# Norm roots taken on columns of tokens, and both attention key heads in one projection unit

## The diff under test

A new class `Root` makes the factor per token. The sums of squares are taken with the squares as the stationary operand and one column of ones as the moving one, four products of 128 x 128 x 1 for each tile of squares, so that a token's sum stands at one partition in one of four columns; partial sums of several tiles stand in columns of their own and VectorE adds them. Scaling, square root and reciprocal work on 128 x 4. Then four products against the identity spread the columns over all partitions again as 128 x 512 in the same bank, and ScalarE copies them to `rstd`. The spread is put into the next unit's product, before its tile 3 (or between other products); the last norm reads it from PSUM. Tables of ScalarE are loaded as before.

The keys of both heads come in one unit: two loads take 64 columns of each head's weights from every tile, the product leaves head 0 at partitions 0 to 63 and head 1 at 64 to 127, and two transfers on GpSimd's queue copy each to the other half. The unit stands fifth among the now eleven early ones. In the mLSTM stage, taking a product out of PSUM is a step of its own ahead of the convolution, and one weight split of ScalarE goes ahead of the gates' exponential.

```diff
+class Root:
+    def pe_sums(self, pe, squares, part=0):
+        for j in range(TT):
+            c = part * TT + j
+            ins = p.nc.tensor.matmul(p.ps[:, self.bank, c:c + 1], squares[:, j * P:(j + 1) * P], p.ones[:, 0:1],
+                                     start=True, stop=True, skip_group_check=True)
+        return ins
+    def dve_parts(self, dve):
+        p.nc.vector.tensor_reduce(p.root[:, :], p.ps[:, self.bank, 0:TT * self.parts].rearrange(
+            "p (k j) -> p j k", j=TT), AX_X, ALU.add).then_inc(self.added.sem, 1)
+    def act_make(self, act):
+        src = p.ps[:, self.bank, 0:TT]
+        if self.parts > 1:
+            act.wait_ge(self.added.sem, self.added.at(1))
+            src = p.root[:, :]
+        a.activation(p.root[:, :], src, ACT.Copy, scale=1.0 / (DK * P), bias=EPS).then_inc(self.made.sem, 1)
+        act.wait_ge(self.made.sem, self.made.at(1))
+        a.activation(p.root[:, :], p.root[:, :], ACT.Sqrt).then_inc(self.made.sem, 1)
+    def dve_invert(self, dve):
+        dve.wait_ge(self.made.sem, self.made.at(2))
+        self.p.nc.vector.reciprocal(self.p.root[:, :], self.p.root[:, :]).then_inc(self.inverted.sem, 1)
+    def pe_spread(self, pe):
+        pe.wait_ge(self.inverted.sem, self.inverted.at(1))
+        for j in range(TT):
+            ins = p.nc.tensor.matmul(p.ps[:, self.bank, j * P:(j + 1) * P], p.root[:, j:j + 1].to_broadcast([P, P]),
+                                     p.ident[:, :], start=True, stop=True, skip_group_check=True)
+        ins.then_inc(self.spread.sem, 1)
+    def pe_product(self, pe, u, out, rh, rl):
+        def tile(k):
+            if k == 3:
+                self.pe_spread(pe)
+        p.product(pe, u, u % RAW, out, rh, rl, wait_tile=tile).then_inc(p.sig("w_used").sem, 1)
+    def act_keep(self, act, rstd):
+        act.wait_ge(self.spread.sem, self.spread.at(1))
+        self.p.nc.scalar.activation(rstd, self.p.ps[:, self.bank, :], ACT.Copy).then_inc(self.kept.sem, 1)
...
 class Norm:
     def act_root(self, act):
-        a.activation(self.rstd, ps[:, self.bank, :], ACT.Copy, scale=1.0 / (DK * P), bias=EPS).then_inc(self.ro.sem, 1)
-        act.wait_ge(self.ro.sem, self.ro.at(1))
-        a.activation(self.rstd, self.rstd, ACT.Sqrt).then_inc(self.ro.sem, 1)
+        self.root.act_make(act)
     def dve_root(self, dve):
-        dve.wait_ge(self.ro.sem, self.ro.at(2))
-        self.p.nc.vector.reciprocal(self.rstd, self.rstd).then_inc(self.rd.sem, 1)
-        dve.wait_ge(self.rd.sem, self.rd.at(1))
+        if self.root.parts > 1:
+            dve.wait_ge(self.ss.sem, self.ss.at(DK))
+            self.root.dve_parts(dve)
+        self.root.dve_invert(dve)
     def pe_sum(self, pe, k):
-        p.nc.tensor.matmul(p.ps[:, self.bank, :], p.ones[:, :], self.s2[:, k % 2, :], start=k == 0, stop=k == DK - 1
-                           ).then_inc(self.ss.sem, 1)
+        self.root.pe_sums(pe, self.s2[:, k % 2, :], k).then_inc(self.ss.sem, 1)
     def pe_total(self, pe):
-        p.nc.tensor.matmul(p.ps[:, self.bank, :], p.ones[:, :], self.total, start=True, stop=self.summed == DK
-                           ).then_inc(self.ss.sem, self.summed)
+        self.root.pe_sums(pe, self.total).then_inc(self.ss.sem, self.summed)
...
-EARLY = (30, 28, 29, 20, 21, 22, 23, 24, 25, 26, 27, 31)
+KEYS_AT = 28
+EARLY = (30, 20, 21, 22, KEYS_AT, 23, 24, 25, 26, 27, 31)
...
 EvenFront.sync
+            if EV_ORDER[n] == KEYS_AT:
+                for g, done in enumerate((self.first_keys, p.sig(f"w_loaded{slot}"))):
+                    c = slice(64 * g, 64 * g + 64)
+                    sp.dma_start(tiles(p.raw[:, slot, :])[:, :, c], tiles(w[KEYS_AT + g, :, :])[:, :, c]
+                                 ).then_inc(done.sem, 16)
+                continue
 EvenFront.gpsimd
+        pool.wait_ge(self.early_out.sem, self.early_out.at(EARLY.index(KEYS_AT) + 1))
+        for k in range(2):
+            have, want = slice(64 * k, 64 * k + 64), slice(64 - 64 * k, 128 - 64 * k)
+            pool.dma_start(b["kd"][want, k, 64:64 + T], b["kd"][have, k, 64:64 + T]).then_inc(self.keys_copied.sem, 16)
 EvenFront.tensor
+            if n == 1:
+                self.norm.root.pe_product(pe, u0 + 1, p.ps[:, self.EARLY_BANK[1], :], p.hh, p.hl)
+                continue
...
+        pe.wait_ge(self.keys_copied.sem, self.keys_copied.at(32))
 EvenFront.vector
-            elif i < 30:
-                ins = v.tensor_tensor(b["kd"][:, i - 28, 64:64 + T], ps, rstd, ALU.mult)
+            elif i == KEYS_AT:
+                for g in range(2):
+                    r = slice(64 * g, 64 * g + 64)
+                    ins = v.tensor_tensor(b["kd"][r, g, 64:64 + T], ps[r, :], rstd[r, :], ALU.mult)
...
 EvenSSD.tensor
-        t.matmul(p.ps[:, 3, :], p.ones[:, :], self.total, start=True, stop=True).then_inc(self.ss.sem, 1)
+        self.root.pe_sums(pe, self.total).then_inc(self.ss.sem, 1)
         pe.wait_ge(self.zl.sem, self.zl.at(DK))
-        for k in range(DK, 2 * DK):
+        pe.wait_ge(self.ov.sem, self.ov.at(DK - 1))
+        self.root.pe_product(pe, u0 + DK, p.ps[:, 6, :], p.hh, p.hl)
+        for k in range(DK + 1, 2 * DK):
...
 TopK.tensor
+        self.norm.root.pe_product(pe, u0 + 1, p.ps[:, 5, :], self.norm.hi, self.norm.lo)
-        for n in range(1, L):
+        for n in range(2, L):
...
 Ple.tensor
+                if 4 * j + q == 6:
+                    self.norm.root.pe_spread(pe)
...
         if self.final:
             self.last.pe_total(pe)
+            self.last.root.pe_spread(pe)
 Ple.vector
+            dve.wait_ge(self.last.root.spread.sem, self.last.root.spread.at(1))
             for k in range(DK):
                 v.scalar_tensor_tensor(out=p.x[:, k, :], in0=p.x[:, k, :], scalar=p.col(self.final, k),
-                                       in1=self.last.rstd, op0=ALU.mult, op1=ALU.mult).then_inc(self.fin.sem, 1)
+                                       in1=p.ps[:, self.last.bank, :], op0=ALU.mult, op1=ALU.mult
+                                       ).then_inc(self.fin.sem, 1)
...
 OddMixer.tensor
-            if j < 2:
+            if j == 0:
+                self.norm.root.pe_product(pe, h0, p.ps[:, 0, :], p.hh, p.hl)
+            elif j == 1:
                 p.product(pe, h0 + j, (h0 + j) % RAW, p.ps[:, j, :], p.hh, p.hl).then_inc(used.sem, 1)
 OddMixer.scalar
         split(0, 0)
+        self.norm.root.act_keep(act, self.norm.rstd)
+        split(0, 1)
         act.wait_ge(self.gin.sem, self.gin.at(1))
         a.activation(r["e1"], r["ab"], ACT.Exp, scale=-1.0).then_inc(self.gact.sem, 1)
         act.wait_ge(self.gin.sem, self.gin.at(2))
         a.activation(r["ln"], r["ab"], ACT.Ln).then_inc(self.gact.sem, 1)
-        split(0, 1)
 OddMixer.vector
+        take(0, 0)
         conv(0, 0)
+        take(0, 1)
         link(v.reciprocal(r["rc"], r["ab"]))
```

More of the change, by code:

```diff
@@ L128, in __init__ @@
         self.spare = sb("spare", [P, 1])
+        self.root = sb("root_cols", [P, TT])
         self.ps = ctx.enter_context(nc.psum_tensor("ps", [P, 8, 512], F32))
@@ L274, in start, with __init__, dve_wait @@
     ld.base += 16
+class Root:
+    def __init__(self, p, bank, parts=1):
+        self.p, self.bank, self.parts = p, bank, parts
+        counts = (("root_cols_made", 2), ("root_inverted", 1), ("root_spread", 1), ("root_kept", 1),
+                  ("root_parts_added", 1 if parts > 1 else 0))
+        self.made, self.inverted, self.spread, self.kept, self.added = (Mark(p.sig(n), k) for n, k in counts)
+    def pe_sums(self, pe, squares, part=0):
+        p = self.p
+        for j in range(TT):
[4 more added lines that the diff above has]
+    def dve_parts(self, dve):
+        p = self.p
+        p.nc.vector.tensor_reduce(p.root[:, :], p.ps[:, self.bank, 0:TT * self.parts].rearrange(
+            "p (k j) -> p j k", j=TT), AX_X, ALU.add).then_inc(self.added.sem, 1)
+    def act_make(self, act):
+        a, p = self.p.nc.scalar, self.p
+        src = p.ps[:, self.bank, 0:TT]
[9 more added lines that the diff above has]
+    def pe_spread(self, pe):
+        p = self.p
+        pe.wait_ge(self.inverted.sem, self.inverted.at(1))
[7 more added lines that the diff above has]
+                self.pe_spread(pe)
+        p = self.p
+        p.product(pe, u, u % RAW, out, rh, rl, wait_tile=tile).then_inc(p.sig("w_used").sem, 1)
+    def act_keep(self, act, rstd):
+        act.wait_ge(self.spread.sem, self.spread.at(1))
+        self.p.nc.scalar.activation(rstd, self.p.ps[:, self.bank, :], ACT.Copy).then_inc(self.kept.sem, 1)
+    def dve_wait(self, dve):
+        dve.wait_ge(self.kept.sem, self.kept.at(1))
@@ L283, in __init__ @@
         counts = (("norm_hi", DK if pair else 0), ("norm_lo", DK if pair else 0), ("squared", DK),
-                  ("sumsq", DK), ("root", 2), ("norm_rstd", 1), ("squares_added", self.summed - 1 if total is not None else 0))
-        self.nh, self.nl, self.sq, self.ss, self.ro, self.rd, self.sa = (Mark(p.sig(n), k) for n, k in counts)
```

(55 more changed lines are left out.)

## What the kernel has to compute

```python
def rmsnorm(x, g, eps=1e-6):
    xf = x.astype(F32)
    y = xf * lax.rsqrt(jnp.mean(xf * xf, axis=-1, keepdims=True) + eps)
    return (y * g.astype(F32)).astype(x.dtype)

def even_mixer(h, w_in, ...):
    proj = h @ w_in
    z, xbc, dt_raw, q, k, v = jnp.split(proj, [o1, o2, o3, o4, o5], axis=-1)
    y_ssm = mamba2_group(z, xbc, dt_raw, ...)      # ends in rmsnorm(y * silu(z), out_norm)
    y_att = swa_group(q, k, v, sinks)              # 16 query heads, 2 key heads of 64
    return jnp.concatenate([y_ssm, y_att], axis=-1) @ w_out

for i in range(DEPTH):
    h = rmsnorm(x, norm_mix[i])
    x = x + mixer(h)                               # even_mixer, then mlstm_mixer
    x = x + peer(rmsnorm(x, norm_ffn[i]), ...)
    gate = sigmoid(rmsnorm(x, norm_ple[i]) @ ple_gate[i])
    x = x + gate * (p[i] @ ple_w[i])
return rmsnorm(x, norm_final)
```

## The kernel as it stood

| | |
|---|---|
| time, median of three | 4248.63 us (4247.73 to 4251.1) |
| the profiled execution's own time | 4250.18 us |
| its span | 4248.7 us |
| TensorE matmul busy | 4185.4 us (99%) |
| TensorE weight load busy | 3421.3 us (81%) |
| VectorE busy | 2731.2 us (64%) |
| ScalarE busy | 2064.9 us (49%) |
| GpSimd busy | 1319.8 us (31%) |
| mean granted TensorE clock | 0.994 |
| chain that ended last | PE 83%, DVE 6%, ACT 5%, issue 4%, POOL 1% |

### Profiler output for the unedited kernel

The page is one execution under the profiler, slowest core; times in us unless marked ns, Lnnn a source line. Parts: engine busy times, 40 slices in busy tenths (PEclk is TensorE's granted clock), DMA queues, the critical chain, the costliest instruction groups (busy, mean ns, idle before and its releaser), DMA issues.

```text
span 4248.7 us, 61062 instructions
## 1 busy us (share of the span) xinstructions
PE 4185.4 (99%) x19171; PEld 3421.3 (81%) x19171; DVE 2731.2 (64%) x5672; ACT 2064.9 (49%) x4042; POOL 1319.8 (31%) x1648
## 2 busy tenths in 40 slices
PE   8998999999999999999999999999999999999998
PEld 6666888888888888888788888888888888888886
DVE  3647898777764444444777765997778744444445
ACT  3756333877763333333555553335777833333334
POOL 0311446877750000001200002457778710000001
PEclk9999999999999999999999999999999999999999
DMA  3112334555566565652222223335555575655542
GB/s 116 60 58 77 110 117 158 206 188 186 184 248 233 173 217 173 205 185 99 84 86 84 89 84 105 111 134 195 185 205 181 203 275 176 214 176 202 188 138 85
DMA packets 181372, 657.75 MB, mean 155 GB/s; under 512 B 17664, under 2 KB 17792, under 8 KB 176352
## 3 DMA queue, kind: packets, MB, share of 16 engines
q1 hardware_dynamic: 102960, 371.41, 25.7%
q0 software_dynamic: 41392, 217.39, 14.5%
q10 hardware_dynamic: 36864, 67.13, 4.3%
HBM read 511.09 MB, written 144.77 MB: 154 GB/s over the span
## 4 chain that ended last, share of the span: by engine, by line
PE 83%; DVE 6%; ACT 5%; issue 4%; POOL 1%; ACTq 0%; DVEq 0%; POOLq 0%
PE ps L185 76%; PE ps L1564 2%; ACT first_scaled L1583 2%; ACT w_hi L158 1%; DVE od_tmp L371 1%; POOL w_lo L171 1%; DVE w_lo L164 1%; PE ps L1147 1%; PE ps L874 1%; PE ps L1837 1%; ACT gelu L1074 0%; PE ps L2063 0%; PE ps L522 0%; PE ps L523 0%; DVE gate_group L1493 0%
## 5 line engine op out<-in xcount | busy, mean ns | idle before, releaser
L164 DVE TENSOR_TENSOR w_lo<-w_raw,w_hi 128x1024 fp32r<-128x1024 f32 x585 | 719.4, 1230 | 1050.2 <-ACT w_hi L158 1046.4
L158 ACT ACTIVATE w_hi<-w_raw 128x1024 fp32r<-128x1024 f32 x694 | 734.6, 1058 | 1096.9 <-PE ps L185 961.1
L185 PE MATMUL ps<-h_hi,w_hi 128*128 128x512 f32 x3080 | 1214.4, 394 | 20.6 <-DVE h_lo L314 10.7
L185 PE MATMUL ps<-h_hi,w_lo 128*128 128x512 f32 x3080 | 1201.2, 390 | 0.0
L185 PE MATMUL ps<-h_lo,w_hi 128*128 128x512 f32 x3080 | 1200.5, 390 | 0.0
L185 PE MATMUL ps<-y_hi,w_hi 128*128 128x512 f32 x2368 | 926.6, 391 | 2.4 <-POOL w_lo L171 1.7
L185 PE MATMUL ps<-y_hi,w_lo 128*128 128x512 f32 x2368 | 923.3, 390 | 0.0
L185 PE MATMUL ps<-y_lo,w_hi 128*128 128x512 f32 x2368 | 923.0, 390 | 0.0
L1545 POOL TENSOR_SCALAR second_hot<-iota,token_keys 128x128 fp32r<-128x128 f32 x1024 | 724.9, 722 | 0.0
L185 PEld LDWEIGHTS ps<-h_hi,w_hi 128*128 128x128 f32 x3080 | 579.2, 188 | 152.1 <-issue 22.5
L185 PEld LDWEIGHTS ps<-h_hi,w_lo 128*128 128x128 f32 x3080 | 578.9, 188 | 122.6
(11 more groups left out here) (347 smaller groups left out, 3529.3 us busy)
## 6 DMA issues: line engine op xcount, KB each, us to landing
w_raw<-in_u SPq DMA_DIRECT2D x256, 512.0 KB, 3.3
w_raw<-in_v SPq DMA_DIRECT2D x256, 512.0 KB, 3.3
gates<-gate_group POOLq DMA_DIRECT2D x36, 2048.0 KB, 7.9
acts<-gelu ACTq DMA_DIRECT2D x256, 256.0 KB, 2.1
gate_block<-gates POOLq DMA_DIRECT2D x32, 2048.0 KB, 18.0
gelu_block<-acts POOLq DMA_DIRECT2D x30, 2048.0 KB, 11.5
w_raw<-in_od_in SPq DMA_DIRECT2D x65, 512.0 KB, 3.3
w_raw<-in_ev_in SPq DMA_DIRECT2D x33, 512.0 KB, 3.3
```

Of the source, the lines that this page charges most:

```text
L158: self.nc.scalar.activation(self.wh[:, slot % SPL, :], self.raw[:, slot, :], ACT.Copy).then_inc(self.sig("w_hi_ready").sem, 1)
L164: self.nc.vector.tensor_tensor(self.wl[:, slot % SPL, :], self.raw[:, slot, :], self.wh[:, slot % SPL, :].bitcast(F32), ALU.subtract).then ...
L185: ins = self.nc.tensor.matmul(out, a[:, s, w], b[:, k, :], start=first and j == 0 and m == 0, stop=last and j == n - 1 and m == 2)
```

## On the chip

The edit hardly moved the run time (+0.39%).

The changed kernel takes 4266.09 us (median of 6 runs, 4264.0 to 4267.62) against 4248.83 us of the kernel before beside it: a ratio of 1.0039, 95% interval 1.0029 to 1.0049, 17.3 us slower. The profiled execution took 4264.0 us, the fastest of the six, so the two traces differ by less than the medians, 13.8 us of span (4262.5 against 4248.7).

A forecast was written before the change was run, and what follows sets the result against it. The prediction took the matrix engine to bound nearly all of the kernel, plus waits for a root at a few places. Terms: −5.5 + 5.2 + 0.8 + 0.5 − 2.5 = −1.5 us, giving 4247 us, range 4240 to 4253.

The forecast's parts named there:

- forecast of no change: Whole kernel: terms sum to −1.5 us, predicted 4247 us; chance of staying within 0.2% put at 0.82.
- the first norm at +0.8 us in all: First norm: sums cost some 0.9 us more and the spread 1.0, against the lost wait for the root: +0.8.
- +5.2 in five places: Out norm, two norm_ffn, two norm_ple: about +1.2 us each, less 0.8 us of covered waits in the expert stages.
- +0.5 ahead of the mLSTM: Before the mLSTM: root of 3.37 us leaves the chain, but spread and gates' exponential wait: +0.5 us.
- −2.5 at the end: Very end: bare reciprocal, 4.6 us with both 512-wide activations, gives way to small steps, low-clock spread, no copy: −2.5.
- second step: Embedding stages, among the five saturated places: added sums and spread on the matrix engine cost about +1.2 us each.
- One unit less: Before the attention: one projection unit of 24 products dropped, −5.5 us, and nothing else fills that stretch.
- strongest counter-case: Key unit's load in 256-byte pieces and later exponential each stall the matrix engine some 5 us: 4258 us; slower 0.06.

## Looking back

### Why the forecast of no change was wrong

**The main cause: in the first norm the one-column sums left the matrix engine at its low clock level.** The forecast priced those sums at the full rate, 1.03 us a tile, and the first norm at +0.8 us in all; it took the engine's rate for given. (By its own price eight sums make 1.4 us more, not the 0.9 in its sum; that is a small slip beside the miss.) The unit behind the root began 9.2 us later (42.1 against 32.93 us). In the kernel before, the first projection unit alternates three 512-column products with a 512-column sum, and the products reach 0.70 us for three by 22 us. In the changed kernel three products alternate with eight one-column passes, and up to 34 us they take 1.49 us and the sums 1.50, with the engine busy for the whole of 24 us. With the first norm's root alone put back as before, the kernel took 4256.1 us instead of 4266.1. And with eight further 512-column products put between the same one-column sums, whose result nobody reads, the engine came to its full rate at 18 us and the sums fell from 1.50 to 0.79 us. So it is not the sums' length at the full rate that costs: there they are shorter than the wide ones (0.79 against 0.86 us). It is the level that they leave the whole unit at, 24 products and the sums themselves.

The Trainium skill, "TensorE: Matmul & The Clock Gate", section "What's actually happening", says that the throttled state is the default and activity releases it. The trace agrees as far as both kernels begin at the low level; but in the changed kernel the engine was busy for all of 24 us and was not released. The Trainium skill, "TensorE: Matmul & The Clock Gate", section "Wait — 56ns, not 53.3ns?", puts the step of 512-column products at 426.7 ns cold and 215.7 ns warm; the trace's 0.43 us agrees, and its 0.227 us lies 5% above.

**The other roots cost more than was forecast, too.** The forecast had +3.2 us for the seven other norms together (+5.2 in five places, +0.5 ahead of the mLSTM, −2.5 at the end). With the key unit in both, the kernel with these seven roots took 4256.1 us and the one with all old roots 4243.0: +13.1 us. In the traces of the full change and of the kernel before, the difference grew by 13.6 us behind the first scores of the SSD: 5.0 in the two embedding stages, 1.7 ahead of the mLSTM's loop, 2.6 and 1.9 in the stretches that hold the out norm and the two expert stages' norms, 3.7 in the expert stages behind them, and −1.3 at the end.

**A second step failed in the two embedding stages.** The forecast had +1.2 us in each for sum and spread. Each became 2.5 us longer (from 11.9 to 14.4 us). The passes were sized well: the sum takes 0.79 us (1.03 forecast, 0.86 before), the spread 0.89 (1.0 forecast). What was missed is that the matrix engine now waits for the root in the middle of a unit, and that VectorE's small reciprocal had kept its old place behind a weight split. VectorE by time in the first of these stages of the changed kernel:

```profile
2018.64 1.23 DVE L165 TENSOR_TENSOR w_lo<-w_raw,w_hi 128x1024 fp32r<-128x1024 f32 x1 [5.96 <-ACT w_hi L159]
2019.78 0.17 DVE L314 RECIPROCAL root_cols<-root_cols 128x4 f32<-128x4 f32 x1
```

The columns were ready for it at 2017.7 us; the split that stands ahead waited for ScalarE until 2018.64. The matrix engine's waits for the columns in the changed kernel (us in all, times, longest); two of the three are the embedding stages', 1.1 us each:

```profile
PE ps L321 <- DVE root_cols L314: 3.2, 3, 1.1
```

With this reciprocal moved ahead of the split, in the kernel whose first norm was put back, 4256.1 us became 4253.9, the two waits were gone, and the stage took 13.0 us: 1.1 over the kernel before, about what the forecast had said. In the kernel before, the reciprocal of 3.35 us ended at 2020.15 us, behind the start of the gate's products at 2017.73, and cost nothing: only the taking out of those products needed it.

**The end gained half of what was forecast.** The forecast was −2.5 us for the bare reciprocal; in the traces the difference fell by 1.3 us there, from 15.1 to 13.8. The reciprocal went from 3.37 to 0.19 us, but at a granted clock of 0.53 and 0.50 the last sum took 1.82 us and the spread 2.09, and the sum ended behind the load of the square root's table. That part varies: in the kernel with the moved reciprocal the clock fell later, and the same sum took 1.05 us.

**Ahead of the mLSTM's loop** 1.7 us were lost instead of 0.5. The forecast expected the root's spread and a weight split ahead of the gates' exponential to delay the gates. The exponential did begin 2.6 us behind its input, but the gates' rows reached the matrix engine only 0.2 us later than this stage had begun (6.45 us against 6.24). The engine had come earlier and waited longer for them, first in the kernel before, then in the changed one:

```profile
PE ps L2082 <- ACT od_gate_rows L2167: 1.2, 1, 1.2
```

```profile
PE ps L2185 <- ACT od_gate_rows L2271: 5.2, 1, 5.2
```

The other 1.5 us were lost behind this wait, at a granted clock of 0.52 against 0.74 in the same work before. The next products on the chain, before and after:

```profile
2099.42 1.12 PE ps L2056 x2
2100.55 3.71 PE ps L2063 x8
```

```profile
2105.87 2.07 PE ps L2157 x2
2107.94 4.57 PE ps L2164 x8
```

The moved weight split was not tried alone.

**What was right.** One unit less is 5.5 us on the engine that bounds (the difference of 9.2 us fell to 3.5 behind it); with the key unit's change alone the kernel took 4243.0 us against 4250.4. The strongest counter-case named was two stalls of some 5 us, for the key unit's load in pieces of 256 bytes and for the later exponential, giving 4258 us. Half of it fell: the load made nothing wait (207 products ran over it in 46.98 us without a gap). The other half came in part: the wait for the gates was 5.2 us, but it cost 1.7. The out norm and the first expert stage's norm cost about what was said (some 2 us together): the difference grew by 2.6 us over the stretch that holds both, from the SSD's first scores to the expert stage's loop.

**What stays open.** The SSD's granted clock falls for short stretches at other moments in every trace. In the kernel before two of them lie ahead of its first scores at 285.67 us, where the changed kernel had none (1.00 from 255 to 285 us); behind them the difference between the traces was 3.3 us smaller. First the kernel before, then the changed one (start and end, length; busy us and count of PE, PEld, DVE, ACT, POOL; granted clock, DMA share, GB/s):

```profile
271.75:275.15 3.40, 3.40 (x10) 2.62 (x9) 0.87 (x1) 3.40 (x3) 0.40 (x1) 0.51 0.00 0
...
282.10:288.90 6.80, 6.80 (x21) 4.60 (x21) 1.97 (x9) 0.21 (x1) 0.69 (x1) 0.50 0.02 5
```

```profile
271.75:275.15 3.40, 2.47 (x16) 1.50 (x16) 0.71 (x2) 2.09 (x3) 0.41 (x2) 1.00 0.02 5
...
282.10:288.90 6.80, 6.80 (x33) 4.72 (x34) 1.97 (x9) 3.55 (x2) 0.53 (x1) 0.81 0.02 5
```

And 2.8 us arose between the second layer's expert loop and its embedding stage, where no line was changed. This is hardly the scatter of the runs: in one traced execution each, the stretch took 1541.4 and 1541.6 us in the two traced kernels with all old roots, 1544.2 to 1544.4 in the four that have this layer's new roots and one key unit, and 1542.7 in the one with all new roots and two key units. So most of it goes with the change, and no run shows how.

### What to carry to other kernels

A change that makes operations smaller on the engine that bounds the kernel is to be priced with the rate that it leaves the engine at, not only with their own lengths: 8 passes of one column cost 0.79 us or 1.50, and the 24 wide products beside them doubled with them. Where a result that was needed late is now taken up inside the bound engine's queue, every step that makes it is on the path, and its place in the other engines' queues has to be moved too. A long operation on an engine that is off the path, here a reciprocal of 3.4 us, may be hidden already; look for what waits for it before taking it away.

### What the runs showed of the hardware that was not expected

The matrix engine was busy without a gap for 24 us and stayed at the low clock level; eight more 512-column products, whose result nobody reads, brought it to the full level, and the kernel's median time was 3 us lower with them (the ranges overlap). At the full rate a one-column fp32 pass with 128 x 128 weights takes 0.1 us (0.79 for eight), less than the 0.128 us that the 16-column passes of the SSD's prologue had suggested. Square root, scaling and reciprocal on 128 x 4 take about 0.2 us each, against 0.6, 0.6 and 3.35 us on 128 x 512.
